# Moving the projection unit of each step of the opening stage between its conditioning units, and its low half from GpSimd to VectorE

**Profiler page.** How to read it: one execution, slowest core, us unless ns; L and a number is a source line. 1 busy time by engine, 2 the same in 40 slices (tenths; PEclk the granted TensorE clock), 3 DMA queues, 4 the chain that set the end, 5 groups by cost and what they waited for, 6 DMA issues and landing times.

```text
span 582.1 us, 6513 instructions; the slowest of 8 cores (570.6 to 582.1 us)
## 1 busy us (share of the span) xinstructions
PE 493.2 (85%) x2304; PEld 386.1 (66%) x2304; DVE 451.7 (78%) x574; ACT 272.0 (47%) x370; POOL 250.2 (43%) x133
## 2 busy tenths in 40 slices
PE   4338868999998869989898989988999899977974
PEld 1336656787776658768687657767788786566551
DVE  3617867978899879999979888797988878346574
ACT  4762323342424426656463655445446446413663
POOL 0015745977788938747522333333315323011001
PEclk9678879999999979989999999998989999987997
DMA  8859959889998889998978978896859888164781
GB/s 228 271 149 321 327 171 331 285 314 298 340 324 276 256 238 344 324 344 267 346 242 275 309 256 275 258 311 194 276 171 327 287 283 291 61 239 145 227 184 38
DMA packets 46841, 151.37 MB, mean 260 GB/s; under 512 B 5472, under 2 KB 6512, under 8 KB 46103
## 3 DMA queue, kind: packets, MB, share of 16 engines
q1 hardware_dynamic: 46745, 150.94, 81.0%
q0 software_dynamic: 32, 0.01, 0.0%
q10 hardware_dynamic: 32, 0.01, 0.0%
HBM read 150.39 MB, written 0.55 MB: 259 GB/s over the span
## 4 chain that ended last, share of the span: by engine, by line
PE 44%; DVE 24%; DMA 15%; issue 6%; ACT 4%; POOL 3%; SPq 3%; DVEq 0%; ACTq 0%
DMA w_raw<-stream 12%; DVE w_lo L1037 10%; PE bank L547 8%; PE bank L548 8%; PE bank L549 8%; DVE w_raw L1084 6%; PE bank L553 4%; PE bank L554 4%; ACT w_hi L870 3%; DMA x_sb<-x 3%; POOL w_lo L1363 2%; DVE prob L1250 2%; PE bank L576 2%; SPq L510 1%; PE bank L817 1%
## 5 line engine op out<-in xcount | busy, mean ns | idle before, releaser
L870 ACT ACTIVATE w_hi<-w_raw 128x1024 fp32r<-128x1024 f32 (+7 forms) x209 | 186.8, 920 | 191.0 <-DMA w_raw<-stream 104.3
L1363 POOL TENSOR_TENSOR w_lo<-w_raw,w_hi 128x1024 fp32r<-128x1024 f32 (+8 forms) x61 | 149.0, 2446 | 224.5 <-ACT w_hi L870 224.2
L1037 DVE TENSOR_TENSOR w_lo<-w_raw,w_hi 128x1024 fp32r<-128x1024 f32 (+3 forms) x148 | 181.2, 1258 | 45.8 <-ACT w_hi L870 45.4
L547 PE MATMUL bank<-w_hi,h_hi 128*128 128x512 f32 (+1 forms) x192 | 73.0, 380 | 18.6 <-DVE w_lo L1037 16.8
L548 PE MATMUL bank<-w_lo,h_hi 128*128 128x512 f32 (+1 forms) x192 | 70.8, 369 | 0.0
L549 PE MATMUL bank<-w_hi,h_lo 128*128 128x512 f32 (+1 forms) x192 | 70.7, 368 | 0.0
L553 PE MATMUL bank<-w_hi,own 128*128 128x512 f32 (+2 forms) x144 | 55.8, 395 | 5.8 <-DVE w_lo L1037 5.4
L547 PEld LDWEIGHTS bank<-w_hi,h_hi 128*128 128x128 f32 x192 | 38.2, 199 | 28.3 <-DVE w_lo L1037 13.0
L1084 DVE CUSTOM_DVE_ANT_0 w_raw<-w_raw,c_bc,b 128x1024 f32<-128x1024 f32 x16 | 31.2, 1948 | 31.7 <-DMA w_raw<-stream 31.7
L547 PE MATMUL bank<-h_hi,w_hi 128*128 128x512 f32 x112 | 46.4, 415 | 10.0 <-ACT xo_T L905 4.9
L554 PE MATMUL bank<-w_lo,own 128*128 128x512 f32 (+2 forms) x144 | 52.4, 370 | 0.0
(11 more groups left out here) (216 smaller groups left out, 861.1 us busy)
## 6 DMA issues: line engine op xcount, KB each, us to landing
w_raw<-stream SPq DMA_DIRECT2D x225, 512.0 KB, 7.0
w_raw<-stream SPq DMA_DIRECT2D x34, 256.0 KB, 6.3
w_raw<-stream SPq DMA_DIRECT2D x17, 448.0 KB, 5.8
x_sb<-x SPq DMA_DIRECT2D x4, 1024.0 KB, 12.1
w_raw<-stream SPq DMA_DIRECT2D x9, 320.0 KB, 6.2
w_raw<-stream SPq DMA_DIRECT2D x8, 274.0 KB, 4.3
w_raw<-stream SPq DMA_DIRECT2D x8, 262.0 KB, 5.5
bias_t<-t_rows SPq DMA_DIRECT2D x6, 128.0 KB, 6.7
```

The lines of the kernel that those rows point to most:

```text
L547: pe.matmul(dst, a_hi, b_hi, start=first, stop=False)
L870: act.activation(split(w)[0], raw(w), ACT.Copy).then_inc(hi_done, 1)
L1037: dve.tensor_tensor(lo, raw(w), hi.bitcast(F32), ALU.subtract).then_inc(lo_done, 1)
L1363: pool.tensor_tensor(lo, raw(w), hi.bitcast(F32), ALU.subtract).then_inc(pool_lo, 1)
```

**Starting point.**

| | before |
|---|---|
| median of 3 runs | 583.89 us (583.1 to 584.07) |
| the profiled execution | 583.93 us |
| its span on the slowest core (core 6) | 582.1 us |
| TensorE busy | 493.2 us (85%) |
| VectorE busy | 451.7 us (78%) |
| ScalarE busy | 272.0 us (47%) |
| GpSimd busy | 250.2 us (43%) |
| mean DMA rate | 260 GB/s |
| spans of the cores | 570.6 to 582.1 us, granted clock 0.936 to 0.950 |

**Task.**

```python
c_act = jax.nn.silu(c)
mod = c_act @ w_ada[l] + b_ada[l]              # (2048) @ (2048 x 6144)
shift, scale, gate = jnp.split(mod, 3, axis=-1)
h = _rms_norm(x, pre_norm[l]) * (1.0 + scale[:, None]) + shift[:, None]
proj = h @ w_in[l]                             # h: 512 x 2048
...                                            # convolution, forgetting and sparse attention groups
y = jnp.concatenate([...], axis=-1) @ w_out[l]
x = x + gate[:, None] * _rms_norm(y, post_norm[l])
```

**Patch.** In each of the 16 steps the first unit moves in the stream from behind the four ada units to between the second and the third. Its low half is made by VectorE, after the second ada unit of the step and ahead of the sum of an early piece; GpSimd keeps the low halves of the early pieces and of `h`.

```diff
     for k in range(KT):
-        units += [("ada", (n, half), HALF) for half in range(2) for n in (KT + k, k)]
-        units += [("first", (k,), FIRST_W)] + early(k)
+        units += [("ada", (n, 0), HALF) for n in (KT + k, k)] + [("first", (k,), FIRST_W)]
+        units += [("ada", (n, 1), HALF) for n in (KT + k, k)] + early(k)
...
-POOL_W = [w for w in range(NW) if w < N_FIRST or w > CMP_END + 2 and LOADS[WEIGHTS[w - 1]][0] in LONG
+POOL_W = [w for w in range(NW) if w in EARLY_AT or w > CMP_END + 2 and LOADS[WEIGHTS[w - 1]][0] in LONG
...
-                    if q == FLUSH_AT and k >= 2:
-                        early_sums(k - 2)
+                    if q == FLUSH_AT:
+                        lo_half(FIRST_AT[k])
+                        if k >= 2:
+                            early_sums(k - 2)
...
             for k in range(KT):
-                lo_half(STEP_W[k][0])
                 pool.wait_ge(h_full, k + 1)
...
-            for w in POOL_W[N_FIRST:]:
+            for w in POOL_W[len(EARLY_AT):]:
                 lo_half(w)
```

**Outcome.** Change in run time: +1.2%.

The changed kernel took 591.67 us (median of 4 runs, 588.11 to 592.71) against 583.98 us before (4 runs, 583.1 to 586.18): a ratio of 1.0115, 95% interval 1.0064 to 1.0166. It is slower, by 7.7 us in the medians and by 6.7 us by the ratio. The profiled execution of it took 588.11 us, the shortest of the four.

The account below looks back on a forecast made before the run. The prediction took DMA to set the rate of the opening stage's steps. It summed +1.3 us for the later `h`, +1.2 for the ring and a full VectorE, and -1 for GpSimd to about +1.5: 585.4 us, range 580.5 to 590.

Parts of the forecast that it names:

- the loss where `h_hi` comes late: Opening stage: `h_hi` 1 to 1.5 us later in each step, counted once at the stage's end as +1.3 us.
- That doesn't add up over steps while DMA sets their rate: Opening stage: the later `h_hi` of each step is paid only once, at the stage's end, 1 to 1.5 us.
- the ring and a full VectorE: Opening stage: loads held up by slots given back later, plus VectorE with little idle time left, together +1.2 us.
- a DMA share of only 0.75: Opening stage, 80 to 100 us: loads wait for TensorE to give ring slots back; late in the stage the share is 0.97.
- now also stands still until ScalarE has the high half: VectorE, each step: it waits for ScalarE's high half before its added subtraction; no separate size given.
- The ring, forecast at 0 to 2 us: Load slots: the first unit holds its slot longer, the load waiting for it stands two places earlier; 0 to 2 us.
- VectorE's work was priced at 0.8 us a step: VectorE, opening stage: added 896-column subtraction of 1.1 us, less some 0.3 us for less GpSimd disturbance; mostly absorbed by idle time.
- GpSimd's relief was set at 0.3 us a step: VectorE, opening stage: GpSimd, losing one 2.19 us instruction a step, disturbs VectorE less, by some 0.3 us a step.
- The strongest case for a gain: Opening stage: GpSimd's chain bounds the step; 2.2 us relief gives 0.25 us in each of 16 steps, 580 us; faster overall 0.29.
- 448 KB at 310 GB/s: Load stream, each step: the last ada unit lands where the first unit landed, 1.4 us later by these bytes and rate.

**Why the prediction missed: the sum of the piece stood behind a unit that had just landed.**

**The direction was right, the size and the path were not.** The forecast was 1.5 us slower, 585.4 us, with a range up to 590; it took 591.67, 7.7 us more than before. The opening stage accounts for it: the last `h_hi` comes 8.0 us later (mean over eight cores of the profiled executions), of which 5.8 us are left in the mean span of the cores. The forecast expected the loss where `h_hi` comes late. But TensorE's waits for `h_hi` hardly changed, 2.4 us before and 2.9 after (60 to 200 us, mean over eight cores); it waited for sums, which the forecast had no term for. That the direction came out right is in that part luck.

**The step that failed: "That doesn't add up over steps while DMA sets their rate".** The prediction let `h_hi` come 1 to 1.5 us later in each step and counted that once, plus 1.2 us for the ring and a full VectorE together. The delay did add up: the first `h_hi` came 0.1 us later, the fifth 1.9, the tenth 5.3 and the sixteenth 8.0 (means over eight cores), and the mean step went from 9.83 to 10.40 us. The bandwidth of the DMA engines didn't set the rate: loads wait for slots which TensorE gives back, and TensorE waits for what the loads bring, so a delay in that loop can be paid in every step. The DMA rate between 160 and 180 us fell from 316 to 299 GB/s at a DMA share of 0.97 and 0.98, and moving a single sum within VectorE's queue, with the same loads in the same order, brought the step back to 9.88 us. The prediction had itself noted, for 80 to 100 us, a DMA share of only 0.75 with loads waiting for slots.

**The main cause is the queue of VectorE.** In each step it now makes the low half of the first unit (the projection unit that the change moved), which waits until that unit has landed and been rounded, and only behind that adds up an early piece whose data has long been there. That sum frees the bank which TensorE needs for its next piece. TensorE's waits for such sums rose from 2.5 to 10.2 us (mean over eight cores, 60 to 200 us). With nothing altered but the sum ahead of the low half the kernel took 587.2 us (ratio to before 1.0063, interval 1.0031 to 1.0095); with the sum one ada unit earlier still, 584.1 us in the two undisturbed runs, beside 583.1 for the kernel before, no waits for sums, and a step of 9.88 us, so that 0.52 of the added 0.57 us went with the sum's place. The converse: with the stream in its old order and VectorE making the low half, moving the sum behind that low half made the step grow from 9.73 to 11.70 us, and the kernel was 22.8 us slower than before (mean span of cores 4 to 7). The prediction noted that VectorE "now also stands still until ScalarE has the high half" and didn't ask what stood behind it in that queue.

**The ring, forecast at 0 to 2 us, is real and matters through the same loop.** Giving the first unit's slot back one pass (1.6 us) sooner, with nothing else altered, shortened the step from 10.39 to 10.16 us, TensorE's waits for sums from 10.4 to 6.4 us, and brought the last `h_hi` forward by 4.6 of the 7.6 us that it had lost (cores 4 to 7, traced at different times). SyncE's waits for TensorE's last pass over a first unit rose from 36.7 to 52.4 us (mean over eight cores); they were 57 us in the two kernels with the sum moved forward, whose steps are shorter, so these waits don't measure the ring's cost. How the loss divides between the ring and the sum's place isn't settled: of the 8.0 us by which the last `h_hi` was late, the sum ahead of the low half takes back 3.7 us and the sum one ada unit earlier still 6.9, the sooner slot 4.6 of 7.6 on its cores, which together is more than the loss.

**VectorE's work was priced at 0.8 us a step and cost nothing.** The forecast of 1.1 us for a subtraction holds where GpSimd doesn't run beside it (1.09 us, in the old order); in the change the 16 of them took 1.59 us each on core 6. But GpSimd's relief was set at 0.3 us a step; the ada units of the stage took 23.7 us less (1.5 us a step), which pays for the added 24.7 us of subtractions, and VectorE is busy for 451.8 us after 451.7. With the low half moved to VectorE and the stream left in its old order the kernel took 580.6 us against 583.1 (ratio 0.9957, interval 0.9900 to 1.0015), with a step 0.15 us shorter. The traces show whose doing it is: the last ada unit of a step took 1.63 us on average before, 2.19 with GpSimd's subtraction moved beside it, and 1.28 with that gone (75 to 180 us, mean over eight cores). The Trainium skill, page "SBUF — State Buffer", says in the section "Who interferes with whom" that a VectorE instruction with two SBUF inputs contends with a GpSimd instruction that reads SBUF, and in the section "Summary: rules for kernel authors" that the second one to issue is then blocked until the first finishes. The traces agree in that ada units beside a GpSimd instruction took up to 3.22 us in the change, where those beside none took 1.35 us at most; that the second one stands still the whole time isn't shown.

**The strongest case for a gain that the prediction named, 580 us by relief of GpSimd, needed the other half of the change left out.** With the low half alone moved, the kernel took the 580.6 us just told, close to that figure, though its interval doesn't settle a gain. With the new order of the stream alone, GpSimd still making the low half, it took 590.3 us in the two undisturbed runs (ratio 1.0133, interval 1.0032 to 1.0233). TensorE hardly waited for sums there (0.1 us); GpSimd's subtraction fell on the ada units that `h_hi` waits for, and TensorE's waits for `h_hi` rose from 2.4 to 8.3 us. So the new order costs by one way or the other, unless both the sum is moved and the low half is on VectorE: then the step is 9.88 us, still 0.20 us above that of the old order with VectorE's low half.

A small slip in the prediction's working: 448 KB at 310 GB/s take 1.5 us and not 1.4, which changes nothing here.

**What to carry to other kernels.**

When work that waits for a fresh load is put into an in-order queue, look at what stands behind it there: an instruction that is itself ready but releases a bank or a slot inherits the whole wait, and the place of one 0.68 us sum cost 2 us a step here (9.73 to 11.70 us). A high DMA share doesn't say that the bandwidth sets the rate (0.98 at 299 GB/s here, where 0.97 had gone with 316): if loads wait for slots that the consumer frees, follow the chain of waits round one full turn before deciding that a delay is paid only once.

**What the runs showed of the hardware.**

An elementwise subtraction of 128x896 float32 took 1.08 to 1.10 us on VectorE while GpSimd was idle (the old order with VectorE's low half, 86 of them) and 1.94 us on average, up to 3.27, where a GpSimd instruction ran beside it (the change, 41 of them; both 75 to 178 us, all cores). The Trainium skill, page "VectorE: DVE Perf Modes", section "The TRN2 errata — SBUF-src ops pay a fixed extra latency per instruction", gives (N+151)/0.96 ns for a float32 `tensor_tensor` add. For 896 columns that makes an estimate of 1.09 us, which the subtractions without GpSimd meet. More unexpected was the trade as a whole: taking 48 us of busy time from GpSimd and giving VectorE 24.7 us of subtractions left VectorE's busy time almost unchanged: 0.1 us more on the slowest core, 0.8 us more in the mean over eight cores, and between 4.0 us less and 4.6 us more core by core.
